# Attention in a hybrid encoder layer: exponentials as TensorE weights, with row sums from a column of ones

## The edit

The exponentials of 128 keys by 128 queries become the weights of a matmul, and the values, with a column of ones beside them, stream through: 129 columns, of which the last is the softmax's sum. There are eight such matmuls a step, with queries on partitions in the result; three accumulators share a PSUM bank. The matmul with ones and the adds on VectorE go. Scores are made two steps ahead, and are issued before the values' matmuls of a step; there are four exponential tiles in place of three. At a block's end the reciprocals are of 128 x 3 (or 2), the products are made bank by bank, and the result is transposed by eight TensorE transposes in step 3 of the next block, copied out of PSUM by VectorE and stored with one DMA in place of two. The stage's first loads are ordered by group.

```diff
-        vp = T("vp", [128, NT, 2, 128], BF16)
+        vp = T("vp", [128, NT, 2, 130], BF16)
...
-        pT = [T("pT%d" % i, [128, 1024], BF16) for i in range(3)]
-        asum = T("asum", [128, 512], F32)
-        rec = T("rec", [128, 512], F32)
-        yst = [T("yst%d" % i, [128, 512], BF16) for i in range(2)]
+        pT = [T("pT%d" % i, [128, 1024], BF16) for i in range(NP)]
+        rec = [T("rec%d" % i, [128, 8, 1], F32) for i in range(2)]
+        yq = [T("yq%d" % i, [128, 8, 128], BF16) for i in range(2)]
+        yst = [T("yst%d" % i, [128, 2, 512], BF16) for i in range(2)]
...
+        TURN = 3
+        acc = lambda a: ps[:, 4 + a // 3, (a % 3) * 129:(a % 3) * 129 + 129]
+        bank = lambda k: (3 * k, min(3 * k + 3, 8))
...
-                if n >= 2:
-                    pe.wait_ge(a_p, n - 1)
...
+            def turn(b):
+                pe.wait_ge(a_y, 6 * (b + 1))
+                if b >= 1:
+                    pe.wait_ge(a_ye, b)
+                for a in range(8):
+                    i = pe.transpose(c.psb(7)[:, hs(a)], yq[b % 2][:, a, :], c.identb[:])
+                i.then_inc(a_yt, 1)
...
             scores(0)
+            scores(1)
             for n in range(N):
...
-                if n + 1 < N:
-                    scores(n + 1)
...
                 pe.wait_ge(a_p, n + 1)
-                if kt == 0 and b > 0:
-                    pe.wait_ge(a_y, 2 * b)
-                for j in range(2):
-                    pe.matmul(ps[:, 4 + j, :], vp[:, kt, g, :], pT[n % 3][:, j * 512:(j + 1) * 512],
-                              start=(kt == 0), stop=(kt == NT - 1))
-                pe.matmul(ps[:, 6, :], c.onesb[:], pT[n % 3][:, 0:512], start=(kt == 0), stop=(kt == NT - 1)).then_inc(a_o, 1)
-                if kt == NT - 1:
-                    pe.wait_ge(a_sum, n + 1)
-                    pe.matmul(ps[:, 7, :], c.cst[:, 1, :], asum[:], start=True, stop=True).then_inc(a_den, 1)
+                if n + 2 < N:
+                    scores(n + 2)
+                for k in range(3):
+                    a0, a1 = bank(k)
+                    if kt == 0 and b > 0:
+                        pe.wait_ge(a_y, 6 * (b - 1) + 2 * k + 2)
+                    for a in range(a0, a1):
+                        i = pe.matmul(acc(a), pT[n % NP][:, hs(a)], vp[:, kt, g, 0:129], start=(kt == 0 and a == a0),
+                                      stop=(kt == NT - 1 and a == a1 - 1))
+                    if kt == NT - 1 and k < 2:
+                        i.then_inc(a_ob, 1)
+                i.then_inc(a_o, 1)
+                if kt == TURN and b > 0:
+                    turn(b - 1)
...
+            for b in range(NBLK):
+                if b >= 2:
+                    dve.wait_ge(a_yt, b - 1)
+                for k in range(3):
...
+                    dve.reciprocal(rec[b % 2][:, a0:a1], v[:, :, 128:129]).then_inc(a_y, 1)
+                    dve.wait_ge(a_y, 6 * b + 2 * k + 1)
+                    dve.tensor_tensor(yq[b % 2][:, a0:a1], v[:, :, 0:128], rec[b % 2][:, a0:a1].to_broadcast([128, w, 128]),
+                                      ALU.mult).then_inc(a_y, 1)
+                dve.wait_ge(a_yt, b + 1)
+                if b >= 2:
+                    dve.wait_ge(y_out[b % 2], 16 * (b // 2))
+                dve.tensor_copy(yst[b % 2][:].rearrange("p j t -> p (j t)"), c.psb(7)).then_inc(a_ye, 1)
```

More of the change, by code:

```diff
@@ L88, in stage_consts @@
     cst_in, cst_done = c.sem("cst_in"), c.sem("cst_done")
+    c.cst_done = cst_done
     sp.dma_start(out=c.cst[:], in_=c.cst_d.rearrange("p (a b) -> p a b", a=6)).then_inc(cst_in, 16)
@@ L536, in stage_attn @@
         T = lambda name, shape, dt: c.tile(st, name, shape, dt)
+        NP = 4
         kT = T("kT", [128, 2, SL], BF16)
-        vp = T("vp", [128, NT, 2, 128], BF16)
+        vp = T("vp", [128, NT, 2, 130], BF16)
         qt = [T("qt%d" % i, [128, 2, 512], BF16) for i in range(2)]
-        pT = [T("pT%d" % i, [128, 1024], BF16) for i in range(3)]
-        asum = T("asum", [128, 512], F32)
-        rec = T("rec", [128, 512], F32)
-        yst = [T("yst%d" % i, [128, 512], BF16) for i in range(2)]
+        pT = [T("pT%d" % i, [128, 1024], BF16) for i in range(NP)]
+        rec = [T("rec%d" % i, [128, 8, 1], F32) for i in range(2)]
+        yq = [T("yq%d" % i, [128, 8, 128], BF16) for i in range(2)]
+        yst = [T("yst%d" % i, [128, 2, 512], BF16) for i in range(2)]
         S = c.sem
-        a_kv, a_q = S("a_kv"), [S("a_q0"), S("a_q1")]
-        a_s, a_p, a_o, a_sum, a_den, a_rec, a_y = (S(n) for n in ("a_s", "a_p", "a_o", "a_sum", "a_den", "a_rec", "a_y"))
+        a_kv, a_q = [S("a_kv0"), S("a_kv1")], [S("a_q0"), S("a_q1")]
+        a_s, a_p, a_o, a_ob, a_y, a_yt, a_ye = (S(n) for n in ("a_s", "a_p", "a_o", "a_ob", "a_y", "a_yt", "a_ye"))
         y_out = [S("y_out0"), S("y_out1")]
@@ L550, in stage_attn @@
         N = NBLK * NT
+        TURN = 3
+        acc = lambda a: ps[:, 4 + a // 3, (a % 3) * 129:(a % 3) * 129 + 129]
+        bank = lambda k: (3 * k, min(3 * k + 3, 8))
         def sp_program():
-            sp.dma_start(out=kT[:], in_=c.kT_s.rearrange("g d t -> d g t")).then_inc(a_kv, 16)
             for g in range(2):
-                sp.dma_start(out=vp[:, :, g, :], in_=c.v_s[:, hs(g)].rearrange("(t p) d -> p t d", p=128)).then_inc(a_kv, 16)
+                sp.dma_start(out=kT[:, g], in_=c.kT_s[g]).then_inc(a_kv[g], 16)
+                if g == 0:
+                    sp.dma_start(out=qt[0][:], in_=c.qT_s[0:2].rearrange("h d t -> d h t")[:, :, 0:512]).then_inc(a_q[0], 16)
+                sp.dma_start(out=vp[:, :, g, 0:128], in_=c.v_s[:, hs(g)].rearrange("(t p) d -> p t d", p=128)).then_inc(a_kv[g], 16)
             for b, (g, qb, hp) in enumerate(blocks):
+                if b == 0:
+                    continue
                 h0 = g * 4 + hp * 2
@@ L574, in scores @@
                 i.then_inc(a_s, 1)
-            pe.wait_ge(a_kv, 48)
+            def turn(b):
[5 more added lines that the diff above has]
+                i.then_inc(a_yt, 1)
+            pe.wait_ge(a_kv[0], 32)
+            pe.wait_ge(c.cst_done, 3)
             scores(0)
+            scores(1)
             for n in range(N):
@@ L580, in pe_program @@
                 g = blocks[b][0]
-                if n + 1 < N:
-                    scores(n + 1)
+                if n == N // 2 - 2:
+                    pe.wait_ge(a_kv[1], 32)
                 pe.wait_ge(a_p, n + 1)
-                if kt == 0 and b > 0:
-                    pe.wait_ge(a_y, 2 * b)
-                for j in range(2):
-                    pe.matmul(ps[:, 4 + j, :], vp[:, kt, g, :], pT[n % 3][:, j * 512:(j + 1) * 512],
-                              start=(kt == 0), stop=(kt == NT - 1))
-                pe.matmul(ps[:, 6, :], c.onesb[:], pT[n % 3][:, 0:512], start=(kt == 0), stop=(kt == NT - 1)).then_inc(a_o, 1)
-                if kt == NT - 1:
-                    pe.wait_ge(a_sum, n + 1)
-                    pe.matmul(ps[:, 7, :], c.cst[:, 1, :], asum[:], start=True, stop=True).then_inc(a_den, 1)
+                if n + 2 < N:
[12 more added lines that the diff above has]
+                    turn(b - 1)
+            turn(NBLK - 1)
         def act_program():
@@ L596, in act_program @@
                 act.wait_ge(a_s, n + 1)
[L597 to L600, removed]
+                if n >= NP:
+                    act.wait_ge(a_o, n - NP + 1)
+                act.activation(out=pT[n % NP][:], in_=ps[:, 2 * (n % 2):2 * (n % 2) + 2, :].rearrange("p a b -> p (a b)"),
                                func=AF.Exp, scale=SCALE).then_inc(a_p, 1)
@@ L603, in dve_program @@
         def dve_program():
[L604 to L625, removed]
+            dve.memset(vp[:, :, :, 128:130], 1.0).then_inc(c.cst_done, 1)
@@ new lines, in dve_program @@
+            for b in range(NBLK):
+                if b >= 2:
+                    dve.wait_ge(a_yt, b - 1)
+                for k in range(3):
+                    a0, a1 = bank(k)
+                    w = a1 - a0
+                    v = ps[:, 4 + k, 0:w * 129].rearrange("p (a e) -> p a e", a=w)
+                    if k < 2:
+                        dve.wait_ge(a_ob, 2 * b + k + 1)
+                    else:
+                        dve.wait_ge(a_o, (b + 1) * NT)
+                    dve.reciprocal(rec[b % 2][:, a0:a1], v[:, :, 128:129]).then_inc(a_y, 1)
[6 more added lines that the diff above has]
+                dve.tensor_copy(yst[b % 2][:].rearrange("p j t -> p (j t)"), c.psb(7)).then_inc(a_ye, 1)
@@ L629, in pool_program @@
                 h0 = g * 4 + hp * 2
-                for j in range(2):
-                    pool.wait_ge(a_y, 2 * b + j + 1)
-                    pool.dma_start(out=c.mixT_s[h0 + j][:, qb * 512:(qb + 1) * 512], in_=yst[j][:]).then_inc(y_out[j], 16)
+                pool.wait_ge(a_ye, b + 1)
+                pool.dma_start(out=c.mixT_s[h0:h0 + 2].rearrange("h d t -> d h t")[:, :, qb * 512:(qb + 1) * 512],
```

(3 more changed lines are left out.)

## What the kernel has to compute

```python
def block(qblk):
    sc = jnp.einsum('bkgqd,bksd->bkgqs', qblk, kt).astype(jnp.float32)
    p = jax.nn.softmax(sc, axis=-1).astype(vt.dtype)
    return jnp.einsum('bkgqs,bksd->bkgqd', p, vt)
```

## Where the time went without the edit

| quantity | value |
|---|---|
| median of 3 runs | 5649.62 us |
| profiled execution: its own time | 5633.09 us |
| profiled execution: span | 5631.6 us |
| attention stage in the trace | 1302 to 2953 us of the span |
| TensorE matmuls, busy over the span | 4181.8 us (74%) |
| VectorE, busy over the span | 2969.4 us (53%) |
| ScalarE, busy over the span | 2273.1 us (40%) |

### One profiled run, no edit

One profiled execution on the slowest core, in us unless ns is written; L12 is line 12 of the kernel. 1 busy time (PEld: TensorE's weight loads), 2 busy tenths in 40 slices (PEclk: granted clock), 3 DMA queues, 4 the chain that ended last, 5 costly groups with the idle time before them and its releaser, 6 DMA issues. The chain is left out here.

```text
span 5631.6 us, 78583 instructions; the slowest of 8 cores (5601.5 to 5631.6 us)
## 1 busy us (share of the span) xinstructions
PE 4181.8 (74%) x23590; PEld 2515.0 (45%) x23590; DVE 2969.4 (53%) x4445; ACT 2273.1 (40%) x3600; POOL 723.1 (13%) x590
## 2 busy tenths in 40 slices
PE   2556689996877877787774477887887777777488
PEld 1222233442222222222221377777776666666333
DVE  2777565004555555555556555555555555555322
ACT  4222385335666666666662132222222222222111
POOL 0332232110000000000002011001001111111133
PEclk9767899998999999999996688888887777777697
DMA  4222211321000000000002200000000000000366
GB/s 144 74 82 81 93 51 59 117 92 49 9 12 12 10 10 12 11 9 12 12 6 81 83 7 5 5 5 7 5 5 8 8 9 9 9 9 9 110 216 220
DMA packets 201489, 248.52 MB, mean 44 GB/s; under 512 B 70592, under 2 KB 162896, under 8 KB 199808
## 3 DMA queue, kind: packets, MB, share of 16 engines
q1 hardware_dynamic: 165664, 173.52, 9.9%
q0 software_dynamic: 18528, 65.78, 3.3%
q10 hardware_dynamic: 16896, 4.20, 0.3%
HBM read 163.76 MB, written 79.69 MB: 43 GB/s over the span
## 5 line engine op out<-in xcount | busy, mean ns | idle before, releaser
L600 ACT ACTIVATE sb_pT<-ps 128x1024 bf16<-128x1024 f32 x1024 | 1048.6, 1024 | 599.2 <-PE ps L572 576.3
L613 DVE TENSOR_TENSOR sb_asum<-sb_asum,sb_pT 128x512 f32<-128x512 f32 x992 | 686.5, 692 | 677.0 <-ACT sb_pT L600 673.0
L587 PE MATMUL ps<-sb_pT,sb_vp 128*128 128x512 bf16 x2048 | 636.9, 393 | 336.1 <-DVE sb_yst L625 225.9
L572 PE MATMUL ps<-sb_qt,sb_kT 128*128 128x512 bf16 x2048 | 631.1, 391 | 21.9 <-DMA sb_qt<-qT_s 21.9
L1036 ACT COPY sb_Mk<-ps 128x512 f32<-128x512 f32 x448 | 262.8, 587 | 805.7 <-PE ps L957 713.7
L587 PEld LDWEIGHTS ps<-sb_pT,sb_vp 128*128 128x128 bf16 x2048 | 139.8, 98 | 772.1 <-issue 770.7
L1115 DVE COPY sb_Ak<-ps 128x512 f32<-128x512 f32 x320 | 221.0, 691 | 423.3 <-PE ps L964 423.3
L589 PE MATMUL ps<-sb_pT,sb_onesb 128*128 128x512 bf16 x1024 | 401.0, 392 | 0.0
L957 PE MATMUL ps<-sb_Mk,sb_Ak 128*128 128x128 f32 x3072 | 399.8, 286 | 0.0
L957 PEld LDWEIGHTS ps<-sb_Mk,sb_Ak 128*128 128x128 f32 x3072 | 386.4, 204 | 0.4
L974 PE MATMUL ps<-sb_Xk,sb_Mk 128*128 128x128 f32 x3072 | 377.2, 276 | 1.1
(11 more groups left out here) (201 smaller groups left out, 5919.1 us busy)
## 6 DMA issues: line engine op xcount, KB each, us to landing
sb_xt<-x SPq DMA_DIRECT2D x64, 512.0 KB, 4.7
sb_ropet<-rope SPq DMA_DIRECT2D x96, 256.0 KB, 2.7
sb_wst<-w_in POOLq DMA_DIRECT2D x11, 2048.0 KB, 9.9
szT_s<-sb_fst SPq DMA_DIRECT2D x128, 128.0 KB, 1.8
sb_mx<-mixT_s SPq DMA_DIRECT2D x8, 2048.0 KB, 14.0
sb_sz<-szT_s SPq DMA_DIRECT2D x8, 2048.0 KB, 21.9
out<-sb_yt POOLq DMA_DIRECT2D x32, 512.0 KB, 6.6
bT_s<-sb_fst SPq DMA_DIRECT2D x96, 128.0 KB, 1.8
```

The source lines that it names most:

```text
L572: i = pe.matmul(ps[:, 2 * (n % 2) + j, :], kT[:, g, kt * 128:(kt + 1) * 128], qt[b % 2][:, j, :], start=True, stop=True)
L587: pe.matmul(ps[:, 4 + j, :], vp[:, kt, g, :], pT[n % 3][:, j * 512:(j + 1) * 512], start=(kt == 0), stop=(kt == NT - 1))
L600: act.activation(out=pT[n % 3][:], in_=ps[:, 2 * (n % 2):2 * (n % 2) + 2, :].rearrange("p a b -> p (a b)"), func=AF.Exp, scale=SCALE).then ...
L613: dve.tensor_tensor(asum[:], asum[:], pT[n % 3][:, 512:1024], ALU.add).then_inc(a_sum, 1)
```

## A guess before measuring

ScalarE at 1.08 us a step was taken as the limit: 1024 steps are 1106 us, plus 64 us for block ends and 10 us of start, a stage of 1180 us, 470 us less; kernel 5180 us, range 5100 to 5370 us.

## Measured

The edit saved 10.9% of the run time.

The changed kernel takes 5071.04 us (median of 4 runs, 5036.17 to 5194.64) against 5660.58 us for the kernel before, measured beside it. The ratio is 0.8915, with a 95% interval of 0.8844 to 0.8986: 11% faster. The highest run is one in which one die was clocked lower throughout, and the ratio leaves it out. A fifth run on record, not among the four of the median, took 5009.43 us. The profiled execution took 5036.17 us, with a span of 5034.6 us on its slowest core, core 3.

A forecast was written before the change was run, and what follows sets the result against it.

The forecast's parts named there:

- neither engine alone holds the stage: Attention stage before the change: ScalarE and TensorE wait for each other in turn, so a pair of steps lasts 2.61 us.
- A short matmul with its own weight load costs about 57 ns: Values' matmuls of 129 columns in the attention stage: about 57 ns each, read from quick groups of four transposes.
- forecast from transposes in the projection: TensorE's work in an attention step after the change: 2 x 0.21 + 8 x 0.057, or 0.88 us.
- ScalarE needs 1.08 us from start to start and becomes the limit: Exponentials of the attention stage after the change: 1.08 us a step, 1024 x 1.08 is 1106 us.
- the same sum: Attention stage: 1106 us of steps, 64 us for block ends and slower clock, 10 us of start, 1180 us in all.
- 10 us of start: Start of the attention stage: 10 us added to the steps and block ends.
- About 2 us lost at each block's end: End of each attention block: about 1 us reaching ScalarE and 1 us for a slower clock, 64 us in all.
- a slower clock afterwards: After each attention block's end: an allowance of 1 us a block, since the granted mean was 0.93.
- The way to a slower kernel: Attention steps: short streams keep TensorE slow, 1.75 us a step, stage 1790 us, kernel 5790 us; chance of slower 0.10.
- the slow case: Groups of four transposes: the next matmul starts 0.39 us after them, about 97 ns for each short matmul.

## Looking back

### Why the prediction was right in direction and too cautious in size

The prediction was 5180 us, with a range of 5100 to 5370 us; the kernel takes 5071 us. It was right that the kernel would be faster, and in the main for the reasons given; the time lies 29 us below the range.

**The main cause.** The change saves 605 us between the first and the last exponential of the attention stage (1646.7 us before, 1041.6 us after, on a core that is granted the full clock there after the change), and the saving comes in three parts:

| part | how it was priced | us |
|---|---|---|
| short reciprocals at a block's end | reciprocals taken at full width again: 1301.5 in place of 1041.6 us, with a slower clock behind the longer wait | 260 |
| scores two steps ahead | done alone in the kernel before: 1646.7 to 1428.8 us; undone alone in the changed one: 1041.6 to 1259.7 us | 218 |
| less work for TensorE in a step | what is left | 127 |

The third part is a remainder. It agrees with the steps themselves: with only the scores made two steps ahead in the kernel before, a step takes 1.079 us, in the changed kernel 0.956 us, and the difference times 1024 is 126 us.

Thus in this kernel the column of ones matters most by what it makes possible: with queries on partitions the softmax's sums are one column each, and the reciprocal shrinks from 3.36 us for 512 columns to 0.17 us for 3. That it also saves TensorE's ones matmul is the smallest part.

**The prediction said that before the change neither engine alone holds the stage: right.** With only the scores made two steps ahead in the kernel before, a step fell from 1.31 to 1.079 us, which is TensorE's own five matmuls of 0.216 us. The chain from exponential to values' matmuls to scores to exponential was what held two steps at 2.61 us; the changed kernel with the scores one step ahead has it again, 2.365 us for two steps.

**A short matmul with its own weight load costs about 57 ns: right.** They start 0.056 us apart, and TensorE's work in a step is about 0.87 us, as forecast from transposes in the projection (0.88 us). The Trainium skill's page "TensorE: Matmul & The Clock Gate", section "Back-to-back issue gap", puts the sustained figure for 128 columns at about 81 ns; this trace shows 56 ns, and the measurement decides.

**ScalarE needs 1.08 us from start to start and becomes the limit: this is the step that failed.** A step takes 0.956 us, and ScalarE alone needs less still: the shortest time from one exponential's start to the next is 0.92 us. The 1.08 us were read off two exponentials that stood together as 2.10 us in the timeline of the kernel before, from 2152.39 us on. They were not back to back: the second was waiting for its scores. The scores of that second exponential are in the same timeline (kernel before, core 5):

```profile
2152.66 0.59 PE L572 MATMUL ps<-sb_qt,sb_kT 128*128 128x512 bf16 x2
```

They end at 2153.25 us, and the exponential starts at 2152.39 + 2.10 - 1.02, or 2153.47 us, 0.22 us behind them. The first exponential of the pair, too, starts 0.22 us after its scores' end (2151.58 + 0.59 us, against 2152.39 us). So 1.08 us was TensorE's time for five matmuls, passed on; the gap that it left on ScalarE, about 0.06 us, is too short for the view to print as idle.

Nor is ScalarE alone the limit after the change. The scores have two pairs of PSUM banks, so an exponential, the scores that go into its banks next and the exponential of these follow each other: 1.02 us of exponential, 0.15 us to the scores, 0.59 us of scores and 0.15 us to the exponential are 1.91 us for two steps, or 0.956 us a step. Every second exponential starts 0.15 us behind the end of its scores, the delay that is also seen where ScalarE had been idle; it comes 0.99 us behind its neighbour, and the one between 0.92 us. With half of the values' matmuls left out a step took the same 0.96 us, so the sum of TensorE's work is not the limit; this run could not tell ScalarE from the loop, since the left-out matmuls are no part of it, and the timelines do. A third pair of banks for the scores was not tried (the kernel's eight banks are taken). By 0.92 us a step it could save at most 0.036 us x 1024, or 37 us, as an estimate.

The error of the forecast is 0.124 us x 1024, or 127 us. Without it the same sum gives 5053 us, 18 us from the measured median and inside the range of its runs. The sum's 10 us of start stand on no row; from the first scores to the first exponential 2.3 us passed (1289.8 to 1292.1 us, core 0).

The Trainium skill's page "ScalarE: Activation LUTs", section "Step-by-step: what each stage is for", gives 0.833 ns an element whatever the function. By that, as an estimate, 1024 elements take 0.853 us, a bound below the 0.92 us measured here; a pace of 1.08 us would have looked slow beside it.

**About 2 us lost at each block's end: right in size, partly by luck.** A block of 32.55 us is 32 steps of 0.956 us and 2.0 us. The forecast had 1 us from the reciprocals and products and 1 us from a slower clock afterwards. The changed kernel shows 1.32 us of waiting for the accumulators, 0.31 us for the transposes in step 3, which the forecast did not have, and smaller delays in the rest; and no slower clock: it is granted at 1.00 through the stage on this core. With the reciprocals at full width the wait is 8.14 us, and only then do the steps behind it stretch to 1.71 us.

**The way to a slower kernel, short streams that hold TensorE at its lower level, did not come.** (It was priced with 0.39 us for four transposes in the slow case, where the row shown gives 0.38; nothing hangs on that.) TensorE's matmuls came without long gaps, and the granted clock in the stage rose from 0.93 to 1.00.

### What to carry to other kernels

Before an engine's pace is taken from two operations that stand together in a timeline, look at what the second one waits for: start it from its input's end, and if the delay is the same as at a start that is listed as a wait, the spacing belongs to the producer. The same look is due after the change: leaving out work of an engine tells nothing of a loop that this work is no part of. When two engines feed each other, price three things separately: the chain at the present look-ahead, each engine's own work in a step, and the end of a block; here each had a price of its own, and they added up to within a few microseconds. In this kernel, where a block's end stands on the path, the layout with the softmax's rows on partitions was worth more for the size of its reciprocals (260 us) than for the matmuls it saved (127 us).

### What the runs showed of the hardware that was not expected

Exponentials with records of 1.02 us start 0.92 us apart at the shortest, so a record's duration is not the engine's pace. In the changed kernel they start 0.92 and 0.99 us apart by turns; the longer of the two holds a wait for scores that no view lists as one.

Two of the eight cores of the profiled execution, 2 and 3, had a granted clock of 0.81 for 422 us in the middle of the attention stage, while core 0 kept 1.00. Busy time in that stretch (TensorE, weight loads, VectorE, ScalarE, GpSimd, then the granted clock), first core 3:

```profile
1500.00:1920.00 420.00, 409.49 (x3839) 285.97 (x3837) 30.20 (x83) 383.05 (x376) 7.98 (x11) 0.81 0.05 16
```

and core 0 of the same execution:

```profile
1500.00:1920.00 420.00, 395.37 (x4143) 276.60 (x4225) 33.47 (x91) 396.08 (x413) 9.19 (x13) 1.00 0.06 17
```

Core 3 makes 376 exponentials where core 0 makes 413. Its timeline in that stretch shows a uniform slowing, not a mixture of full and half speed:

```profile
1906.79 0.70 PE L580 MATMUL ps<-sb_qt,sb_kT 128*128 128x512 bf16 x2
...
1907.32 0.71 PE L609 MATMUL ps<-sb_vp,sb_pT 128*128 128x129 bf16 x8
...
1907.85 0.70 PE L580 MATMUL ps<-sb_qt,sb_kT 128*128 128x512 bf16 x2
```

Two scores take 0.53 us to the start of the values' matmuls, where core 0 has 0.43 us. A step takes 1.06 us, against TensorE's 0.87 us at full clock: at 0.81 TensorE is the limit again, and the stretch from first to last exponential on core 3 is 1079.4 us (1291.5 to 2370.9 us) in place of 1041.6 us. So the changed kernel leaves TensorE a margin of a tenth, and such a stretch uses it up; the time of the slowest core moves with it. The Trainium skill's page "TensorE: Matmul & The Clock Gate", section "Seeing it yourself", tells of a limit at 13/16 of the clock that takes a whole die and holds while the load lasts. The level agrees with the 0.81 of this trace; the extent doesn't: all eight cores ran the same dense matmuls, two of them were slowed, and for 422 us of some 1080. In the changed kernel with the scores one step ahead it was again two neighbours, cores 4 and 5, for 353 us. What set it off was not tried.
